# Attention heads as one row of query blocks, with the next head's keys ahead of one pair's products

### What is the reference?

```python
def _mla_attend(q_nope, q_rope, ckv, k_rope, w_ukv, w_o):
    kvu = (ckv @ w_ukv).reshape(B, Lk, N_HEADS, NOPE_DIM + V_DIM)
    k_nope, v = kvu[..., :NOPE_DIM], kvu[..., NOPE_DIM:]
    ...
        s = (jnp.einsum('bqhd,bkhd->bhqk', qn_b, k_nope)
             + jnp.einsum('bqhr,bkr->bhqk', qr_b, k_rope))
        p = jax.nn.softmax(s.astype(jnp.float32) * ATTN_SCALE, axis=-1).astype(v.dtype)
        return jnp.einsum('bhqk,bkhd->bqhd', p, v)
    ...
    return o @ w_o
```

### What does the change do?

The two heads of a pair no longer end separately. In the new row of blocks, round 6 forms the scores of the head's context block, then a job with the next head's keys, then, as a job of its own, the values' products with blocks 5 and 6; rounds 7, 8 and 0 form the scores of the next head's blocks 1 to 3, and blocks 7 and 8 and the context block are multiplied behind scores of the next head. (`weighted(ps, h, 2)` takes blocks 5 and 6, `weighted(ps, h, 3)` blocks 7 and 8, `None` the context block.) The split of the next head's queries moves with its keys. Weights of keys and values share one slot, loaded a pair ahead; the output units have the other. The pair's output jobs stand behind round 0 of the next pair's first head, with the next pair's value jobs between the two output units. The last head ends as before. The number of matmuls is the same. Of the diff, TensorE's part and the core of ScalarE's and VectorE's:

```diff
@@ -506,12 +508,18 @@
             self.unit([(h * 512, 512, q[:, :, 2 * i + h, 0:NOPE]) for h in range(2)])
             self.unit([(h * 256, 256, q[:, :, 2 * i + h, NOPE:]) for h in range(2)])
         kv = d["b_w_ukv"][0].rearrange("(k p) (h c) -> p k h c", p=P, c=NOPE + VD)
-        with repeat(self.eng, HEADS // 2, (self.U, 4)) as i:
+        def kv_units(pair):
             for part in range(2):
-                self.unit([(n * 256, 256, kv[:, n, bass.ds(2 * i, 2), part * P:part * P + P])
+                self.unit([(n * 256, 256, kv[:, n, bass.ds(2 * pair, 2), part * P:part * P + P])
                            for n in range(CT)])
+
+        kv_units(0)
+        with repeat(self.eng, HEADS // 2 - 1, (self.U, 4)) as i:
+            kv_units(i + 1)
             self.out_unit(d["b_w_o"][0], 2 * P * i, 0)
             self.out_unit(d["b_w_o"][0], 2 * P * i, 1)
+        for half in range(2):
+            self.out_unit(d["b_w_o"][0], 2 * P * (HEADS // 2 - 1), half)
         self.in_unit(d["f_w_in"][1], 0)
         self.in_unit(d["f_w_in"][1], FF)
 
@@ -934,15 +942,13 @@
...
+    def turn_probs(self, s, rest, off):
+
+        k = self.k
+        self.eng.wait_ge(k.p_ready, self.B.at(off))
         for lo, hi in prob_groups(s, rest):
             self.turn([k.pr[s % 3][:, b * P:(b + 1) * P] for b in range(lo, hi)])
 
-    def head_pair(self):
+    def next_head_ready(self):
+
+        k, J = self.k, self.J
+        self.G.step()
+        self.eng.wait_ge(k.q_ready, self.G.at())
+        self.eng.wait_ge(k.freed[J.odd(-1)], J.half(-1) + 1)
+
+    def head_round(self, h, s, before=True, ahead=True):
+
+        if s == 7:
+            self.turn_probs(6, True, 0)
+            self.turn_probs(7, False, 1)
+            if ahead:
+                self.next_head_ready()
+        elif s == 8 and not ahead:
+            self.turn_probs(7, True, 0)
+        if ahead or s == 8:
+            ps = self.open()
+        if ahead:
+            last = self.scores(ps, (s + 3) % 9, s - 1 if 0 < s < 7 or s == 8 else None)
+        if s % 2 == 0 and (s or before) and not (s == 6 and self.keys_first):
+            self.probs_turned()
+            last = self.weighted(ps, h if s else 1 - h, s // 2 - 1 if s else None)
+        if ahead or s == 8:
+            self.close(last)
+
+    def head_rest(self, h, ahead=True):
+
+        self.keys_first = ahead
+        for s in range(1, 9):
+            self.head_round(h, s, True, ahead or s < 7)
+            if s == 6 and ahead:
+                if h == 1:
+                    self.unit_ready()
+                self.keys_job(1 - h)
+                ps = self.open()
+                self.probs_turned()
+                self.close(self.weighted(ps, h, 2))
+            if s != 7:
+                self.turn_probs(s, False, 1)
+            self.B.step()
+
+    def head_first(self, h, before):
+
+        self.head_round(h, 0, before)
+        self.turn_probs(0, False, 1)
+        self.B.step()
+
+    def pair_out(self, unit):
+
+        k = self.k
+        self.unit_ready(unit)
+        for n in range(DT // 2):
+            ps = self.open()
+            self.close(self.parts(ps, [self.weight(OUT_SLOT, a * 512 + n * P) for a in range(2)],
+                                  [(k.oh[:, a, :], k.ol[:, a, :]) for a in range(2)]))
+
+    def heads(self):
         k, pe = self.k, self.eng
-        ku, vu = self.U.odd(), self.U.odd(1)
+        assert self.U.odd() == KV_SLOT
         self.unit_ready()
-        for h in range(2):
-            if h == 0:
-                self.keys_job(0, ku)
-                self.unit_ready(1)
-                self.values_job(range(0, 6), vu)
-                self.values_job(range(6, 11), vu)
-
-
-            else:
-                self.U.step(2)
-            self.G.step()
-            pe.wait_ge(k.q_ready, self.G.at())
-            for s in range(-2, 9):
-
-                job, late = s + 2 < 9, s - 1 if s >= 1 else None
-                if job:
-                    ps = self.open()
-                    last = self.scores(ps, (s + 3) % 9, late)
-                else:
-                    self.turn_probs(late, True)
-                if s >= 2 and s % 2 == 0:
-                    if not job:
-                        ps = self.open()
-                    self.probs_turned()
-                    last = self.weighted(ps, h, s // 2 - 1)
-                    job = True
-                if job:
-                    self.close(last)
-                if s >= 0:
-                    self.turn_probs(s, False)
-                if s == 7 and h == 0:
-                    self.keys_job(1, ku)
+        self.keys_job(0)
+        self.unit_ready(1)
+        self.values_job(range(0, 6))
+        self.values_job(range(6, 11))
+        self.U.step(2)
+        self.G.step()
+        pe.wait_ge(k.q_ready, self.G.at())
+        for b in range(1, 3):
             ps = self.open()
-            self.probs_turned()
-            self.close(self.weighted(ps, h, None))
-            self.B.step(9)
-            self.O.step(5)
+            self.close(self.scores(ps, b))
+        self.head_first(0, False)
+        with repeat(pe, HEADS // 2 - 1, (self.J, 32), (self.U, 4), (self.T, 50), (self.G, 2),
+                    (self.B, 18), (self.O, 10)):
+            self.head_rest(0)
+            self.head_first(1, True)
+            self.head_rest(1)
+            self.head_first(0, True)
+            self.O.step(10)
+            pe.wait_ge(k.o_ready, self.O.at())
+            self.pair_out(2)
+            self.values_job(range(0, 6))
+            self.values_job(range(6, 11))
...
+    def head_round(self, h, s):
+
+        if s % 2 == 0:
+            self.eng.wait_ge(self.k.mm_done, self.J.at(1))
+        self.turned(s, False)
+        self.exponentials((s + 2) % 9, 3)
+        if s % 2 == 0:
+            self.read_out(h, s // 2 - 1)
+        self.turned(s, True)
+        self.normalise((s + 2) % 9, 3)
+        self.B.step()
+
+    def head_rest(self, h):
+
+        for s in range(1, 6):
+            self.head_round(h, s)
+            if h == 1 and s < 3:
+                self.kv_split(s - 1)
+            if h == 1 and s == 3:
+                self.o_split()
+        self.exponentials(8, 3)
+        self.queries_hi()
+        self.keys_hi()
+        self.eng.wait_ge(self.k.mm_done, self.J.at(1))
+        self.J.step()
+        self.turned(6, False)
+        self.eng.wait_ge(self.k.freed[self.J.odd(-1)], self.J.half(-1) + 1)
+        self.out_hi(h, 2)
+        self.turned(6, True)
+        self.turned(7, False)
+        self.normalise(8, 3)
+        self.B.step()
+        self.exponentials(0, 3)
+        self.turned(7, True)
+        self.normalise(0, 3)
+        self.B.step()
+        self.head_round(h, 8)
+
...
+    def head_first(self, h, before):
+
+        self.maxima(2, 3, CTX if before else 0)
+        self.turned(0, False)
+        self.inverse_sum(3)
+        if before:
+            self.out_lo(1 - h, None)
+
+    def head_round(self, h, s):
+
+        self.maxima((s + 2) % 9, 3, 2 * P if s % 2 == 0 else 0)
+        self.turned(s, False)
+        self.inverse_sum(3)
+        if s % 2 == 0:
+            self.out_lo(h, s // 2 - 1)
+        self.turned(s, True)
+        self.B.step()
+
+    def head_rest(self, h):
+
+        for s in range(1, 6):
+            self.head_round(h, s)
+            if h == 1 and s < 3:
+                self.kv_split(s - 1)
+            if h == 1 and s == 3:
+                self.o_split()
+        self.maxima(8, 3, 0)
+        self.inverse_sum(3)
+        self.queries_lo()
+        self.keys_lo()
+        self.eng.wait_ge(self.k.mm_done, self.J.at(1))
+        self.free(self.nc.vector.tensor_copy(self.k.of[self.O.odd()][:],
+                                             self.k.sets[self.J.odd()][:, 2, 256:512]))
+        self.turned(6, False)
+        self.out_lo(h, 2)
+        self.turned(6, True)
+        self.turned(7, False)
+        self.B.step()
+        self.maxima(0, 3, 0)
+        self.inverse_sum(3)
+        self.turned(7, True)
+        self.B.step()
+        self.head_round(h, 8)
+
```

More of the change, by code:

```diff
@@ L61 @@
 T0_PROBS = T0_HEAD + 3 * GT + 6 + 4
+KV_SLOT, OUT_SLOT = 1, 0
 SWAP = [(p + 16) % 32 for p in range(32)]
@@ L936, in attention, with keys_job @@
                 self.U.step()
-        with repeat(pe, HEADS // 2, (J, 34), (self.U, 4), (self.T, 50), (self.G, 2),
-                    (self.B, 18), (self.O, 10)):
-            self.head_pair()
+        self.heads()
     KEY_CH = ((0, 480), (480, 944), (944, KEYS))
-    def keys_job(self, h, s):
-        k, nc = self.k, self.nc
+    def keys_job(self, h):
+        k, nc, s = self.k, self.nc, KV_SLOT
         ps = self.open()
@@ L953, in keys_job, with values_job @@
         self.close(last)
-    def values_job(self, blocks, s):
-        k, nc = self.k, self.nc
+    def values_job(self, blocks):
+        k, nc, s = self.k, self.nc, KV_SLOT
         ps = self.open()
@@ L960, in values_job @@
             for n in range(CT):
```

(250 more changed lines are left out.)

### Where does the old version spend its time?

The page is one execution under the profiler, slowest core; times in us unless marked ns, Lnnn a source line. Parts: engine busy times, 40 slices in busy tenths (PEclk is TensorE's granted clock), DMA queues, the critical chain, the costliest instruction groups (busy, mean ns, idle before and its releaser), DMA issues.

```text
span 3543.6 us, 48384 instructions
## 1 busy us (share of the span) xinstructions
PE 3278.3 (93%) x18847; PEld 3162.1 (89%) x18847; DVE 1806.1 (51%) x3033; ACT 940.3 (27%) x1275; POOL 163.8 (5%) x201
## 2 busy tenths in 40 slices
PE   7899999997999999999879889898978999999997
PEld 4799999996999999999779778778778999999996
DVE  7766887877333333333744555555554333333333
ACT  4222211113211111111412455454543111111114
POOL 3000000002000000000400000000000000000002
PEclk8899999998999999999889999999988999999998
DMA  5344342330111111111103100010100111111111
GB/s 204 123 146 131 104 124 93 103 108 24 42 42 41 41 43 46 38 45 39 42 26 117 66 20 27 26 35 13 32 13 24 45 44 40 43 41 41 41 42 60
DMA packets 272683, 210.41 MB, mean 59 GB/s; under 512 B 15102, under 2 KB 243756, under 8 KB 272572
## 3 DMA queue, kind: packets, MB, share of 16 engines
q1 hardware_dynamic: 260908, 163.50, 15.2%
q0 software_dynamic: 11664, 45.39, 3.6%
HBM read 185.10 MB, written 23.76 MB: 59 GB/s over the span
## 4 chain that ended last, share of the span: by engine, by line
PE 81%; DVE 10%; ACT 5%; issue 3%; DMA 1%; SPq 0%; POOL 0%; ACTq 0%; DVEq 0%; POOLq 0%
PE set L545 68%; PE set L990 4%; PE set L978 3%; PE turned L728 2%; ACT tmp L1053 2%; DVE soft L2298 1%; PE set L622 1%; DVE tmp L1767 1%; ACT pr L1053 1%; DVE hlo L1776 1%; PE set L963 1%; DVE ptl L2314 1%; PE set L951 1%; DVE pah L1889 1%; DVE x L1744 1%
## 5 line engine op out<-in xcount | busy, mean ns | idle before, releaser
L545 PE MATMUL set<-hhi,whi 128*128 128x384 f32 x2856 | 660.9, 339 | 11.4 <-DVE wlo L1661 6.2
L545 PE MATMUL set<-hlo,whi 128*128 128x384 f32 x2856 | 655.4, 337 | 0.0
L545 PE MATMUL set<-hhi,wlo 128*128 128x384 f32 x2856 | 653.9, 336 | 0.0
L1965 DVE SCALAR_TENSOR_TENSOR x<-set,mod,x 128x128 f32<-128x128 f32 x744 | 413.3, 611 | 299.9 <-PE set L545 299.9
L545 PEld LDWEIGHTS set<-hhi,whi 128*128 128x128 f32 x2856 | 514.9, 191 | 14.0 <-issue 8.4
L545 PEld LDWEIGHTS set<-hlo,whi 128*128 128x128 f32 x2856 | 515.8, 190 | 0.0
L545 PEld LDWEIGHTS set<-hhi,wlo 128*128 128x128 f32 x2856 | 514.4, 190 | 0.0
L1661 DVE TENSOR_TENSOR wlo<-wraw,whi 128x1024 fp32r<-128x1024 f32 x207 | 252.0, 1219 | 469.0 <-ACT whi L1053 439.4
L1053 ACT ACTIVATE whi<-wraw 128x1024 fp32r<-128x1024 f32 x207 | 217.4, 1052 | 708.6 <-PE set L545 701.4
L1053 ACT ACTIVATE tmp<-set 128x1152 f32<-128x1152 f32 x97 | 109.9, 1133 | 843.4 <-PE set L545 834.0
L545 PE MATMUL set<-ghi,whi 128*128 128x384 f32 x1296 | 295.0, 335 | 6.2 <-ACT tmp L1053 6.2
(11 more groups left out here) (233 smaller groups left out, 4165.7 us busy)
## 6 DMA issues: line engine op xcount, KB each, us to landing
wraw<-in_f_w_in SPq DMA_DIRECT2D x176, 256.0 KB, 3.0
adu<-in_ada_w SPq DMA_DIRECT2D x48, 512.0 KB, 6.1
wraw<-in_f_w_out SPq DMA_DIRECT2D x88, 256.0 KB, 2.7
wraw<-in_a_w_in SPq DMA_DIRECT2D x64, 256.0 KB, 4.4
v_scratch<-vst POOLq DMA_DIRECT2D x16, 576.0 KB, 3.0
vld<-v_scratch POOLq DMA_DIRECT2D x16, 576.0 KB, 4.5
q_scratch<-tmp POOLq DMA_DIRECT2D x16, 576.0 KB, 3.5
aldr<-in_ada_w SPq DMA_DIRECT2D x8, 1024.0 KB, 11.8
```

What stands on the lines that cost most here:

```text
L545: last = nc.tensor.matmul(ps[:, b, 0:cols], w, m[:, b * cols:(b + 1) * cols], start=(i == 0 and p == 0), stop=(i == n - 1 and p == 2))
L1965: last = v.scalar_tensor_tensor(dst, src, k.mod[:, gate + n, c:c + 1], dst, ALU.mult, ALU.add)
```

### How fast was the old version?

| | |
|---|---|
| median of 3 runs | 3544.51 us (3543.28 to 3547.61) |
| profiled execution | 3545.17 us; span 3543.6 us, granted TensorE clock 0.958 |
| TensorE matmul busy | 3278.3 us (93%) |
| VectorE, ScalarE busy | 1806.1 us (51%), 940.3 us (27%) |
| first job of the first pair of heads | at 1960.3 us |
| first job of the second pair | at 2142.36 us |
| granted clock, 2000 to 2600 us by hundreds | 0.96, 0.98, 0.91, 0.95, 0.97, 0.95 |

### What was predicted before the run?

TensorE was taken to bound attention, waiting mostly at head ends and losing clock; about 6 us gained a pair (10 us if the clock stays), about 25 us over three and a half pairs, giving 3520 us, likely 3497 to 3538 us.

### What happened to the run time?

The kernel needs nearly the same time, 0.36% less.

| | before | after |
|---|---|---|
| median | 3547.15 us | 3532.28 us (3527.51 to 3540.56, 14 runs) |
| ratio, 95% interval | | 0.9964 (0.9955 to 0.9973) |
| profiled execution | 3545.17 us, span 3543.6 us | 3538.44 us, span 3536.9 us |

The kernel became 0.36% faster, about half of the forecast 0.69%. (The ratio is that of the mean times, 3546.2 and 3533.4 us, with one run of before at 7572 us left out; the medians differ by 14.9 us.) Eight of the 14 runs of after took 3527.5 to 3534.0 us at a granted clock of 0.961 or 0.962, the other six 3536.9 to 3540.6 us at 0.958 to 0.960. The profile shows one of the six, so the two traces differ by 6.7 us only. All of it lies in the heads: from the first key job to the last output job 684.0 us became 677.0 us.

The account below looks back on a forecast made before the run.

Parts of the forecast that it names:

- forecast 0.69%: Whole kernel: 3520 us predicted, likely between 3497 and 3538 us; faster by over 0.2% given 0.86.
- what bounds the kernel: Attention: TensorE bounds it, waiting mostly at head ends for low parts of turned probabilities, about 15 us in 146 us.
- The ends: Both head ends of a pair: about 13 us of waits before, of which about 7.5 us would stay.
- The new wait ahead of the output jobs: At a pair's end: output jobs wait for the last head output, about 3.5 us less turning still done.
- the sum of the waits: Per pair of heads: of 13 to 15 us of waits, about 7.5 + 3.5 us would stay.
- the waits inside the rounds: Rounds of a pair: some 2 us of TensorE's waits put there before; none listed among what stays.
- the forecast 25: Over three and a half pairs of heads: about 25 us gained in all.
- its better case: A pair's end and middle: 10 us gained instead of about 6 us if shorter waits let the clock stay.
- the clock's price: Per pair of some 165 us: about 7 us lost at clock 0.95, of which perhaps 4 us would stay.
- The price of the new wait ahead of the output jobs: At a pair's end: some 1.5 us of clock lost, beside the wait of about 3.5 us.
- slower ending: Head ends: VectorE's burst and the output jobs' wait exceed the waits removed, clock falls; about 3556 us, slower given 0.06.

### Why was the prediction right in direction and twice too large?

**Main cause.** The kernel became 0.36% faster because TensorE spends less of the heads at the low clock, and not because it waits less. In the two pairs of heads that can be compared stretch by stretch, the time of a pair fell from 167.4 to 163.8 us on average; the waits went from 16.4 to 17.0 us, while what the low clock costs (busy time times one less the granted clock) fell from 8.8 to 5.7 us. The rest is 1.2 us less busy time a pair. Part of it, by an estimate, are the tails of products ahead of waits, of which there are 69 instead of 85 in all heads. The runs agree: the granted clock of the whole execution was 0.956 to 0.959 before (where it is on record) and 0.958 to 0.962 after, 0.957 and 0.960 on average, which at 92% busy is by an estimate 9 of the 12.8 us between the mean times.

What lets the new order do this is the place of one job. With the products of blocks 5 and 6 put back ahead of the next head's keys, the same row of blocks took 3577.5 us against 3547.2 us before, because VectorE then makes the next head's queries and keys while turned probabilities wait for it (4.60 us instead of 1.07 us). What keeps the gain small is, above all, a wait that the change brought: 4.04 us ahead of the output jobs of three pairs. With one value job moved ahead of it the kernel took 3514.7 us, 17.6 us less than with the change as it is (3532.3 us), so that wait and the clock behind it cost more than the 14.9 us that the change gains.

**Right: what bounds the kernel, and the direction.** Waits for the low parts of turned probabilities at the head ends, and the clock behind them, were what could be gained. The ends came out nearly as forecast: about 13 us of waits a pair were there before, about 7.5 us were expected to stay, and 8.1 us did (1.37 + 0.97 + 0.25 + 0.80 + 0.88 at the pair's middle, 1.28 + 0.29 + 1.27 + 0.18 + 0.80 at its end). The new wait ahead of the output jobs was put at 3.5 us and is 4.04 us.

**Wrong: the sum of the waits.** The forecast let 13 to 15 us of waits a pair fall to 11 us; that was 3 of the 6 us that a pair was to gain. Measured, 16.4 us became 17.0 us. The term that failed is what the sum left out: the waits inside the rounds, put at 2 us before and at nothing after, were 2.3 us before and are 4.9 us after (2.13 + 0.58 + 1.47 + 0.20 + 0.50). With the output jobs' wait, which went from 1.1 to 4.0 us, they take back all that the ends gained. The 2.13 us stand behind the output jobs, where VectorE idles 2.6 us at the jump back of its loop; the change put that jump among the rounds. With the loop over the pairs written out on the three engines the idle time and the wait went, and the kernel took 3524.1 us against 3545.7 us of the kernel before measured beside it: 21.6 us gained, near the forecast 25. Another 2.25 us are in the second head's rounds, where the splits of weights stand; with the splits cut to 16 columns the kernel took 3534.0 us, so they cost nothing that could be measured.

The forecast's arithmetic adds to the miss: 6 us over three and a half pairs are 21 us, and the 10 us of its better case are 35 us; its 25 us lies between the two without being worked out from either. A pair gained 3.6 us.

**The clock: the sum right, one term too small.** The forecast put the clock's price at 7 us a pair, of which 4 us would stay, so 3 us would come back. Over two pairs the price fell from 8.8 to 5.7 us, a recovery of 3.1 us. That this agrees is in part luck: the forecast expected it from less waiting, and the sum of the waits did not fall. The price of the new wait ahead of the output jobs, put at 1.5 us of clock, was too low. In the 6.5 us behind the three such waits the granted clock was 0.55, 0.75 and 0.55, which by an estimate is 2.9, 1.6 and 2.9 us lost, 2.5 us a wait. With 30 unused products in this wait, which do not bring the output jobs forward, the clock there was 1.00 all three times, and the kernel took 3523.6 us, 8.6 us less than the changed kernel's median of other runs.

**The forecast's slower ending** (VectorE's burst at the head ends longer than the waits removed, 3556 us) is a real mechanism, though not this kernel's: it is what happened, at 3577.5 us, once the products of blocks 5 and 6 were put back ahead of the next head's keys.

What the clock is worth shows most clearly without the change: the kernel before, with unused products in its waits at the head ends, took 3515.4 us, with the clock at 1.00 through the pairs; the heads took 661.9 us instead of 684.0 us. TensorE's clock has two levels, 1.2 and 2.4 GHz, and the Trainium skill, "TensorE: Matmul & The Clock Gate" (section "HAM oscillation — how this bites in real kernels"), tells of a kernel whose products start at the low one after every wait and pay for it each time; the trace agrees behind the 4.04 us wait, with 0.61 from 2128.0 to 2134.5 us.

What stays open: why the clock falls behind one wait and not behind an equal one. In the changed kernel a wait of 1.37 us in one pair was followed by a clock of 0.66 (2197 to 2202 us), and the same wait in the next pair by 1.00 (2360 to 2365 us). The runs of the changed kernel spread over 13 us, the longer ones at the lower clock; the profiles, one for each kernel, do not show which wait makes the difference. What makes half of the lower busy time is open too.

### What carries over to other kernels?

When TensorE sets the end, read the granted clock behind each wait together with the wait: here the clock's loss was 36.0 us beside 81.0 us of idle time, and unused products in the waits won about twice what the rewrite did (31.8 us against 14.9 us). When work is moved into a gap, look for the engine that must feed it and keep its long operations off the moment when others queue for it. A wait of 4 us for a small last result needed only one independent job ahead of it here. Ask also where a loop's jump back falls, and who waits for the engine then.

### What did the runs show of the hardware?

- Unused products put into the waits of the kernel before, 50 a pair at 0.12 us each, held the clock: 1.00 instead of 0.95 over a pair, which took 6.1 us less (166.48 to 160.40 us).
- Short waits brought the clock down: in the kernel before, waits of 1.28 us and 0.93 us within 1.6 us of each other were followed by a granted clock of 0.68 and 30 products in 5.32 us instead of 3.87 us.
- At a loop's jump back VectorE issued nothing for 2.58 and 2.67 us; with the loop written out on three engines these idle times were gone. The Trainium skill, "Runtime: NRT & Kernel Launch" (section "Instruction fetch mechanics"), says that a taken branch to a place outside what is already fetched stalls the engine until it is loaded; the trace agrees as far as those 2.6 us, and does not show the fetch itself.
